# Cached attention in a two-layer hybrid decoder: eight slots of turned keys and 512-column score products

### What does this kernel compute?

```python
def fox_sample(q, k, v, logf, k_past, v_past, lf_past):
    scale = HEAD_DIM ** -0.5
    suffix = (lax.cumsum(lf_past, axis=1, reverse=True) - lf_past).transpose(0, 2, 1)
    cn = jnp.cumsum(logf, axis=1).transpose(0, 2, 1)
    lp = jnp.einsum('bqhd,bkhd->bhqk', q, k_past) * scale + cn[..., :, None] + suffix[..., None, :]
    ln = jnp.einsum('bqhd,bkhd->bhqk', q, k) * scale + cn[..., :, None] - cn[..., None, :]
    ln = jnp.where(jnp.tril(jnp.ones((t, t), dtype=bool)), ln, -jnp.inf)
    p = jax.nn.softmax(jnp.concatenate([lp, ln], -1), -1)
    return (jnp.einsum('bhqk,bkhd->bqhd', p[..., :n_past], v_past)
            + jnp.einsum('bhqk,bkhd->bqhd', p[..., n_past:], v))
```

### Which lines change?

All eight blocks of turned keys of a sequence are kept: `kTs` has eight slots, four where the second softmax buffer `pp` and the two slots were, four in the space of `x`. The scores are made once a sequence, at the first step of the next one, as eight products of 512 columns. Key turns alternate between banks 0 and 1; bank 1 also holds the scores. The exponential is written in place (`xs`). The order of key blocks in a score row changes, and `k_place` finds them again. As `x` is used longer, the reload of the tokens (2.25 MB) waits for the last scores and stands behind the load of `w_out[0]`. `wexp` and `vm` are laid out anew to make room.

```diff
-        pp = [carve(r01, (2 + i) * NK * HQ, NK, HQ) for i in range(2)]
-        kTs = [carve(r01, 2176 + i * SLAB, SLAB) for i in range(2)]
...
+        K_SLOTS = 8
+        kTs = [carve(r01, 2 * NK * HQ + i * SLAB, SLAB) for i in range(4)] + [carve(x_words, 5 * SLAB + GW + i * SLAB, SLAB) for i in range(4)]
+        def k_place(k):
+            return k % 4 * 4 + k // 4
...
+            sp.wait_ge(e_kps, upto(e_kps, 8 * DEC_BATCH))
+            sp.dma_start(w_out[0], w_out_l[:, :, 0:SLAB]).then_inc(wout_in, 16)
+            sp.wait_ge(e_row, upto(e_row, 2 * DEC_BATCH))
             for t in tiles:
...
                 sp.dma_start(x[0:rows[t], t, :], row).then_inc(s_x1, 16)
-            sp.wait_ge(e_kps, upto(e_kps, 8 * DEC_BATCH))
-            sp.dma_start(w_out[0], w_out_l[:, :, 0:SLAB]).then_inc(wout_in, 16)
...
             def copy_scores(j):
-                act.wait_ge(e_row, upto(e_row, 8 * j + 8))
+                act.wait_ge(e_row, upto(e_row, 2 * j + 2))
...
                     act.wait_ge(e_kps, upto(e_kps, u + 1))
-                    if u >= 2:
-                        act.wait_ge(e_row, upto(e_row, u - 1))
-                    f(kTs[u % 2], ps[:, 0, :], ACT.Copy).then_inc(e_ksb, 1)
+                    if i > 0:
+                        act.wait_ge(e_row, upto(e_row, 2 * i - 1 + g % 2))
+                    f(kTs[g], ps[:, u % 2, :], ACT.Copy).then_inc(e_ksb, 1)
...
-                    f(pp[(i - 1) % 2], xs[(i - 1) % 2], ACT.Exp).then_inc(e_p, 1)
+                    f(xs[(i - 1) % 2], xs[(i - 1) % 2], ACT.Exp).then_inc(e_p, 1)
...
-            for X in xs:
-                V.memset(X, NEG)
...
-                        dve.wait_ge(e_p, upto(e_p, i - 1))
+                        dve.wait_ge(e_pv, upto(e_pv, i - 1))
+                    V.memset(X[NS:P, KPP, :], NEG)
...
-            def cache_scores(u):
-                r, pair, j = u // 2 % 4, u % 2, u // 8
-                pe.wait_ge(e_ksb, upto(e_ksb, u + 1))
-                if u % 8 == 0 and j >= 1:
-                    pe.wait_ge(e_rsb, upto(e_rsb, j))
-                for a in range(4):
-                    m = mm(ps[a * HQ:(a + 1) * HQ, 1, r * P:(r + 1) * P], qz[:, pair, j, :], kTs[u % 2][:, a * P:(a + 1) * P],
-                           start=(pair == 0), stop=(pair == 1))
-                m.then_inc(e_row, 1)
+            def cache_scores(j):
+                pe.wait_ge(e_ksb, upto(e_ksb, 8 * (j + 1)))
+                for pair in range(PAIRS):
+                    for r in range(4):
+                        m = mm(ps[r * HQ:(r + 1) * HQ, 1, :], qz[:, pair, j, :], kTs[2 * r + pair], start=(pair == 0), stop=(pair == 1))
+                    m.then_inc(e_row, 1)
...
-                    if u >= 1:
-                        pe.wait_ge(e_ksb, upto(e_ksb, u))
+                    if u >= 2:
+                        pe.wait_ge(e_ksb, upto(e_ksb, u - 1))
+                    if g == 1 and i > 0:
+                        pe.wait_ge(e_rsb, upto(e_rsb, i))
                     for a in range(4):
-                        m = tr(ps[:, 0, a * P:(a + 1) * P], kv[:, g // 2 * 4 + a, g % 2 * P:(g % 2 + 1) * P], idn)
+                        m = tr(ps[:, u % 2, a * P:(a + 1) * P], kv[:, g // 2 * 4 + a, g % 2 * P:(g % 2 + 1) * P], idn)
                     m.then_inc(e_kps, 1)
-                if u >= 1 and u <= 8 * DEC_BATCH:
-                    cache_scores(u - 1)
+                if g == 0 and 0 < i <= DEC_BATCH:
+                    cache_scores(i - 1)
```

More of the change, by code:

```diff
@@ L125 @@
     "planned": 2, "n_mean": 5, "n_done": 5, "xT_ps": 20, "z_ps": N_UNITS[0], "ws_ps": 2, "gate_ps": 1, "a_ps": 1,
-    "e_T": 1, "e_cumps": 1, "e_kps": 64, "e_row": 64, "e_psum": 8,
+    "e_T": 1, "e_cumps": 1, "e_kps": 64, "e_row": 16, "e_psum": 8,
     "e_s": 8, "e_mt": 8, "e_bc": 8, "e_pv": 8,
@@ L433, in decoder @@
         ln1 = ring[:, 2, 2 * D_MODEL:4 * D_MODEL]
-        wexp = carve(x_words, 0, HEADS, SEQ)
-        wexp_s = carve(x_words, HEADS * SEQ, HEADS, NS)
-        vm = carve(x_words, HEADS * (SEQ + NS), HEADS, DEC_BATCH * HD)
+        wexp = carve(x_words, 0, NP, HEADS, P)
+        wexp_s = carve(x_words, NP * SLAB, HEADS, NS)
+        vm = [carve(x_words, at, DEC_BATCH * HD) for at in (0, SLAB, 2 * SLAB, NP * SLAB + GW)]
+        K_SLOTS = 8
+        kTs = [carve(r01, 2 * NK * HQ + i * SLAB, SLAB) for i in range(4)] + [carve(x_words, 5 * SLAB + GW + i * SLAB, SLAB) for i in range(4)]
+        def k_place(k):
+            return k % 4 * 4 + k // 4
         CACHE_STEPS = 8 * (DEC_BATCH + 1) + 1
@@ L751, in sync_layer, with load_ln @@
                              allow_slow_non_contiguous=True).then_inc(cs_out, 16)
+            w_out_l = d["w_out"][L].rearrange("o (k p) c -> p (o k) c", p=P)
+            def load_ln(to, name):
+                sp.dma_start(to, d[name][L, :].to_broadcast([P, D_MODEL])).then_inc(ln_par, 16)
+            sp.wait_ge(e_kps, upto(e_kps, 8 * DEC_BATCH))
+            sp.dma_start(w_out[0], w_out_l[:, :, 0:SLAB]).then_inc(wout_in, 16)
+            sp.wait_ge(e_row, upto(e_row, 2 * DEC_BATCH))
             for t in tiles:
@@ L759, in sync_layer @@
                 sp.dma_start(x[0:rows[t], t, :], row).then_inc(s_x1, 16)
-            w_out_l = d["w_out"][L].rearrange("o (k p) c -> p (o k) c", p=P)
-            def load_ln(to, name):
-                sp.dma_start(to, d[name][L, :].to_broadcast([P, D_MODEL])).then_inc(ln_par, 16)
-            sp.wait_ge(e_kps, upto(e_kps, 8 * DEC_BATCH))
-            sp.dma_start(w_out[0], w_out_l[:, :, 0:SLAB]).then_inc(wout_in, 16)
             sp.wait_ge(d_pT, upto(d_pT, NP * HEADS))
@@ L986, in cache_step @@
                     act.wait_ge(e_xs, upto(e_xs, i))
-                    if i > 2:
-                        act.wait_ge(e_pv, upto(e_pv, i - 2))
-                    f(pp[(i - 1) % 2], xs[(i - 1) % 2], ACT.Exp).then_inc(e_p, 1)
+                    f(xs[(i - 1) % 2], xs[(i - 1) % 2], ACT.Exp).then_inc(e_p, 1)
             steps = iter(range(CACHE_STEPS))
@@ L1020, in memory_weights @@
                 c = t * HEADS + h
-                W = wexp[:, h, t * P:(t + 1) * P] if t < NP else wexp_s[0:n, h, :]
+                W = wexp[:, t, h, :] if t < NP else wexp_s[0:n, h, :]
                 act.wait_ge(c_t, upto(c_t, h + 1 if t < NP else HEADS + 1))
@@ L1247, in key_terms @@
                 dve.wait_ge(e_cumps, upto(e_cumps, 1))
-                link(V.tensor_copy(sfx[:, :, KPP - 1, :], ps[:, 5, 0:DEC_BATCH * HEADS].rearrange("p (b h) -> p b h", h=HEADS)), e_cumsb)
+                link(V.tensor_copy(sfx[:, :, k_place(KPP - 1), :], ps[:, 5, 0:DEC_BATCH * HEADS].rearrange("p (b h) -> p b h", h=HEADS)), e_cumsb)
                 for k in range(KPP - 2, -1, -1):
-                    link(tt(sfx[:, :, k, :], sfx[:, :, k + 1, :], lfg[:, :, k + 1, :], ALU.add))
+                    link(tt(sfx[:, :, k_place(k), :], sfx[:, :, k_place(k + 1), :], lfg[:, :, k + 1, :], ALU.add))
             def add_bias(of, i):
@@ L1526, in cache_step @@
                     dve.wait_ge(e_p, upto(e_p, i))
-                    V.tensor_reduce(ptot, pp[(i - 1) % 2].rearrange("p k c -> p c k"), AX.X, ALU.add).then_inc(e_lf, 1)
+                    V.tensor_reduce(ptot, xs[(i - 1) % 2].rearrange("p k c -> p c k"), AX.X, ALU.add).then_inc(e_lf, 1)
                 if i < 0 or i >= DEC_BATCH:
@@ L1575, in row_weights @@
                     bank = (2, 3, 5, 2)[h]
-                    tt(wexp[:, h, :].rearrange("p (t n) -> p t n", t=NP), rep(T("neg_t"), NP), ps[:, bank, :].rearrange("p (t n) -> p t n", t=NP),
+                    tt(wexp[:, :, h, :], rep(T("neg_t"), NP), ps[:, bank, :].rearrange("p (t n) -> p t n", t=NP),
                        ALU.subtract).then_inc(c_t, 1)
@@ L1589, in weigh @@
                     dve.wait_ge(c_w, upto(c_w, HEADS * (t + 1)))
-                    w = by_par(wexp[:, :, t * P:(t + 1) * P] if t < NP else wexp_s[0:NS])
+                    w = by_par(wexp[:, t] if t < NP else wexp_s[0:NS])
                 tt(sw[i % 2][0:n, :, 0:n].rearrange("p (a b) n -> p a b n", a=2), ps[0:n, 6:8, 0:2 * n].rearrange("p a (b n) -> p a b n", b=2),
@@ L1649, in sample_values @@
                 c = COLS[name] + h * HD
-                tt(vm[0:NS, h, :].rearrange("p (b e) -> p b e", b=DEC_BATCH), rep(zt[0:NS, NP, c:c + HD], DEC_BATCH), b3(T("in_seq", NS), HD),
+                tt(vm[h][0:NS, :].rearrange("p (b e) -> p b e", b=DEC_BATCH), rep(zt[0:NS, NP, c:c + HD], DEC_BATCH), b3(T("in_seq", NS), HD),
                    ALU.mult).then_inc(vm_sb, 1)
@@ L2289, in sample_update @@
                     pe.wait_ge(vm_sb, upto(vm_sb, (HEADS if kind == "c" else 0) + h + 1))
-                    m = mm(ps[h % 2 * HD:(h % 2 + 1) * HD, 4 + h // 2, :], kd[i % 2][0:NS, h * HD:(h + 1) * HD], vm[0:NS, h, :], start=True, stop=True)
+                    m = mm(ps[h % 2 * HD:(h % 2 + 1) * HD, 4 + h // 2, :], kd[i % 2][0:NS, h * HD:(h + 1) * HD], vm[h][0:NS, :], start=True, stop=True)
                 m.then_inc(mix_up, 1)
@@ L2326, in cache_values @@
```

(4 more changed lines are left out.)

### What does the profiler show before the change?

The page is one execution under the profiler, slowest core; times in us unless marked ns, Lnnn a source line. Parts: engine busy times, 40 slices in busy tenths (PEclk is TensorE's granted clock), DMA queues, the critical chain, the costliest instruction groups (busy, mean ns, idle before and its releaser), DMA issues.

```text
span 1511.7 us, 19926 instructions
## 1 busy us (share of the span) xinstructions
PE 1363.7 (90%) x7656; PEld 766.2 (51%) x7656; DVE 700.2 (46%) x1397; ACT 315.0 (21%) x637; POOL 131.9 (9%) x118
## 2 busy tenths in 40 slices
PE   8999999989999689999599999998999987999980
PEld 6454446655654445554246554565655453555540
DVE  3686654556654521111435855455676443111117
ACT  2010024423311111111211010443332011111122
POOL 0000201100000060000200002011100005000002
PEclk9999989988689689999799999899897987999995
DMA  9308935677341469999803221567762234999975
GB/s 302 99 16 265 295 85 196 227 188 211 112 139 56 140 235 400 397 404 377 300 34 113 78 66 63 147 245 210 171 244 84 58 139 155 379 397 399 399 297 187
DMA packets 137678, 313.97 MB, mean 208 GB/s; under 512 B 51332, under 2 KB 83076, under 8 KB 116484
## 3 DMA queue, kind: packets, MB, share of 16 engines
q1 hardware_dynamic: 109616, 194.81, 37.4%
q0 software_dynamic: 12672, 86.51, 16.9%
q10 hardware_dynamic: 15316, 31.62, 5.9%
HBM read 265.56 MB, written 47.35 MB: 207 GB/s over the span
## 4 chain that ended last, share of the span: by engine, by line
PE 67%; issue 15%; DVE 8%; DMA 4%; ACT 3%; POOL 2%; ACTq 1%; SPq 0%; POOLq 0%; DVEq 0%
PE ps L2150 16%; PE ps L2521 7%; PE ps L2196 6%; PE ps L2589 4%; PE ps L2345 4%; PE ps L2133 2%; PE ps L2306 2%; DVE z L1228 2%; PE ps L2596 2%; PE ps L2327 2%; DMA ring<-in_w 2%; PE ps L2626 2%; ACT ring L913 1%; PE ps L2433 1%; PE ps L2032 1%
## 5 line engine op out<-in xcount | busy, mean ns | idle before, releaser
L1228 DVE TENSOR_TENSOR z<-z,ps 128x512 f32<-128x512 f32 (+1 forms) x118 | 68.3, 600 | 287.8 <-ACT z L913 212.4
L2150 PE MATMUL ps<-ring,x 128*128 128x512 f32 x400 | 178.6, 601 | 0.0
L913 ACT ACTIVATE ring<-ps 128x512 f32<-128x512 f32 (+2 forms) x186 | 95.8, 542 | 254.3 <-PE ps L2345 138.3
L913 ACT ACTIVATE z<-ps 128x512 f32<-128x512 f32 (+3 forms) x137 | 71.6, 535 | 346.7 <-PE ps L2589 130.2
L2589 PE MATMUL ps<-ring,z 128*128 128x512 f32 x304 | 140.1, 615 | 3.9 <-DMA ring<-in_w 2.3
L2150 PEld LDWEIGHTS ps<-ring,x 128*128 128x128 f32 x400 | 75.2, 192 | 90.4 <-issue 89.4
L2345 PE MATMUL ps<-tab,kbuf 128*128 128x128 f32 x512 | 87.9, 298 | 16.9 <-ACT ring L913 14.7
L2589 PEld LDWEIGHTS ps<-ring,z 128*128 128x128 f32 x304 | 58.0, 196 | 72.5 <-issue 71.6
L865 POOL DMA_INDIRECT kbuf<-in_cache_k,idx_k x32 | 33.8, 1055 | 541.5 <-DVE small L1470 331.1
L2345 PEld LDWEIGHTS ps<-tab,kbuf 128*128 128x128 f32 x512 | 60.1, 150 | 34.8 <-issue 18.1
L2196 PE MATMUL ps<-ring,xT 128*128 128x512 f32 (+1 forms) x192 | 72.7, 537 | 0.8 <-ACT xT L913 0.8
(11 more groups left out here) (287 smaller groups left out, 1896.8 us busy)
## 6 DMA issues: line engine op xcount, KB each, us to landing
ring<-in_w SPq DMA_DIRECT2D x114, 1024.0 KB, 10.9
ring<-in_w_in SPq DMA_DIRECT2D x16, 1024.0 KB, 6.2
expert_rows<-zero SPq DMA_DIRECT2D x1, 13056.0 KB, 54.3
expert_rows<-z ACTq DMA_DIRECT2D x19, 512.0 KB, 7.9
z<-expert_rows ACTq DMA_DIRECT2D x17, 512.0 KB, 11.0
ring<-in_w_in SPq DMA_DIRECT2D x4, 2048.0 KB, 14.3
z<-expert_rows ACTq DMA_DIRECT2D x19, 256.0 KB, 9.2
expert_rows<-z ACTq DMA_DIRECT2D x38, 128.0 KB, 6.2
```

What stands on the lines that cost most here:

```text
L913: return nc.scalar.activation(out, in_, fn, **kw)
L1228: return V.tensor_tensor(out, a, b, op)
L2150: m = mm(ps[:, bank, :], turned[:, k, :], part[:, k, :], start=(k == 0), stop=(k == QK - 1))
```

### How fast was the old version?

| | |
|---|---|
| time, median of 3 | 1504.81 us (1500.6 to 1511.64) |
| the profiled execution's own time | 1513.53 us |
| its span | 1511.7 us |
| PE busy | 1363.7 us (90%), 7656 instructions |
| DVE busy | 700.2 us (46%) |
| ACT busy | 315.0 us (21%) |
| DMA | 313.97 MB, mean 208 GB/s |
| chain that ended last | PE 67%, issue 15%, DVE 8%, DMA 4%, ACT 3% |

### What did the forecast say?

TensorE, busy 90% of the span, was taken to set the pace: 1505 us, less 37 possible gain from score products and second bank, plus 20 of key waits, gave 1488 us, range 1470 to 1503.

### Faster or slower?

The kernel now needs 1.3% more time.

The changed kernel takes 1529.49 us (median of 4, 1526.73 to 1531.05), the kernel before 1508.22 us beside it: a ratio of 1.0128, 95% interval 1.0075 to 1.0181. It is slower by 1.3%, where 1488 us were forecast.

The account below looks back on a forecast made before the run.

Parts of the forecast that it names:

- The score products: Cached attention on TensorE: 256 records of 512 columns replace 1024 of 128, saving 1.7 us a sequence, 27 us in all.
- The second bank: Key turns on TensorE: a second bank takes away some 10 of the 14.7 us of waits, mostly for ScalarE's copy.
- The waits for keys: TensorE waits 1 to 2 us for keys in each of 13 or so sequences, about 20 us given back.
- The reload of the tokens: Moved behind the last scores, its traffic leaves the cached attention; it should still land before the first layer norm.
- The sum: Whole kernel: 1505 - 37 (score products and second bank) + 20 (key waits) = 1488 us.
- The rival of 1508 us: Key gathers take back everything and late token reload delays output projection's weights: 1508 us; slower by over 1% had 0.06.

### Why was the prediction wrong?

The main cause of the loss: with the score products gone from the steps, TensorE came sooner to the keys than their gathers did, and sooner to the results of VectorE and ScalarE than these engines did. It waited more, and behind several of these waits its granted clock fell to 1.2 GHz. Taken as span times mean granted clock (the time at full clock), the changed kernel needs less, 1381 us against 1391; but its mean clock is 0.904 against 0.923, and that costs 31 us. With key gathers a quarter as long, the changed kernel took 1500 us instead of 1529, its clock was 0.915, and its time at full clock fell by 12 us, so more than half of what the key waits cost came through the clock; the kernel before with the same gathers took 1502 us, hardly other than with full ones.

Point by point:

- The score products were to save 1.7 us a sequence, 27 us in all. Counted record by record in the two profiles (an estimate), PE's work at full clock fell by 27 us, but not where the sum looked for it. The block is as estimated (1.74 us, against 1.9). The products of before took less than the 58.0 us of busy time that the sum used, as a record's busy time overlaps the next: counted from start to start, a step had 0.35 us of products, 2.8 us a sequence, so the products themselves save 1.1 us a sequence, 17 us. Another 5 us went from the turns, and the rest from other records; with one bank instead of two the whole saving was 20 us. That the total came out as forecast is luck. With 128-column products in the same block the work was the same, so the width has no part in it.
- The second bank was to save 10 us. With one bank in the changed kernel, span times clock was 1391 us instead of 1381: 10 us, as forecast. The turns' wait for ScalarE's copies fell from 14.7 to 1.1 us.
- The waits for keys were to give back 20 us. They came, but about half as large: the wait before the turns grew from 0.2 to 10.5 us (1.3 to 15.2 before their weight loads), and short gathers took 12 us off span times clock. Left out were the waits for VectorE in the softmax (1.5 us before and 7.5 after at one step, none and 3.0 at the other) and for ScalarE before the prompt's values (9.8 and 12.9): 12 us more. All told, idle time between PE's records rose by 11 us (99 to 111), where the terms forecast 20 - 10 = 10.
- The reload of the tokens was to do no harm. Alone in the kernel before it gave a ratio of 1.0005 (0.9962 to 1.0049).
- The sum then was -37 + 20 = -17 us; at full clock the runs show -10 us on the mean, and work and idle time together -16 us in the profiled pair. The step that failed is that this sum was taken for the time: it put the granted clock at nothing, without a reason. That missing term is +31 us by the runs (+29 in the profiled pair), larger than any other. The rival of 1508 us had only the waits, and missed it too. The page of before had shown that this clock moves, with 6 to 8 tenths in slices 9 to 11 of 40 (302 to 416 us) and 7 to 8 tenths in slices 26, 29 and 31 (945 to 1172 us), all in or beside the cached attention:

```profile
PEclk9999989988689689999799999899897987999995
```

With the short key gathers nearly nothing is gained over the kernel before with the same gathers (1500 and 1502 us), although 21 us are saved at full clock: the clock stays at 0.915 against 0.925. The waits for VectorE's softmax steps are still there (7.6 us against 1.5), and in both layers of that trace the clock fell right behind a 2.07 us pause before the values of the prompt's attention. In the kernels with score products in the steps that pause is 1.12 or 1.13 us, and the clock fell behind it in 2 of 8 traced cases; with the products in one block it is 2.07 or 2.08 us, and it fell in 7 of 8. That the longer pause is what tips the clock there is read from the traces; no run changed this pause alone. Nor is it shown that any wait does it: when the kernel before, with its products untouched, was made to wait 22 us for keys, it took 1541 us instead of 1505, but in its profiled run, the fastest of four, 20 us of that was the waiting and only 2 us the lower clock, which fell mostly inside the waits. What decides that one pause is followed by a costly fall and another is not stays open.

### What carries over to other kernels?

Before work is taken off a TensorE that is nearly always busy, look at what sits just behind it, here gathers that landed 0.15 us late and the softmax steps of VectorE and ScalarE: time freed there turns into pauses, and some of these are paid again in half-clock time. Judge such a change by the mean granted clock apart from the work: span times clock serves for a first look, but it counts half of a wait at the lower clock as loss by the clock, so the trace should be asked whether TensorE was busy or idle in such a stretch. And take the price of short products from start to start of the records, with their neighbours, not from their busy time.

### What was not expected of the hardware?

- Eighteen runs of the kernel before fell into two groups, 12 of 1500 to 1508 us at a clock of 0.922 to 0.928 and 6 of 1515 to 1521 us at 0.915 to 0.921, with the same span times clock. Thirteen later ones were less tidy: two lay between the groups (1510 us at 0.923), and one took 1516 us at 0.928. In the profiled run of the kernel before (1513.5 us), the first layer's prompt attention fell to half clock behind a pause of 1.12 us (granted clock 0.53 from 365 to 392 us), and the second layer's, behind a pause of the same length, did not. 25 us at 0.50 hold the work of 12.5 us at full clock, so one such stretch, with PE busy in it, is worth some 12 us.
- TensorE's clock was at its lower level in pauses too: with later key gathers it was 0.50 from 362 to 369 us and from 1106 to 1111 us, with no record of TensorE, VectorE, ScalarE or GpSimd in either. Such a stretch lowers the mean clock and costs no time of its own.
- Spread over four column groups, 16 records of 512 columns took 1.74 us and 64 records of 128 columns 1.77 us: wide products brought nothing here.
